# Between the loops of a two-layer decoder step: norms tile by tile, router logits as rows, shared pooling, value rows even/odd, copies dealt anew

## The chip, the cores and the metric

The kernel runs on one core of a Trainium2 chip. The metric is the device time of one execution in microseconds (us). Three runs of the kernel before took 1276.45, 1278.0 and 1280.06 us; the median is 1278.0.

## What is computed

One inference step of a two-layer decoder trunk, everything in float32: 256 prompt tokens and 8 samples of one token each, together 264 columns of 1024 channels.

```python
def rms_norm(x, g):
    y = xf * lax.rsqrt(jnp.mean(xf * xf, axis=-1, keepdims=True) + RMS_EPS) * g

# layer 0: attention; layer 1: causal pooling; each is followed by a mixture of experts
up = rms_norm(hp, attn_norm[a])
yp, newp = attn_prompt(up, w_qkv[a], q_norm[a], k_norm[a], w_o[a], rel_bias)   # 3 dilated windows, 16 heads
ys, news = attn_sample(us, caches, ...)       # keys and values of the caches at strides 1, 4, 16, and the new token

# pooling over windows 2, 4, 8, 16, of 256 channels each
parts.append(total / cnt[None, :, None] - uf[:, length - n_out:, sl])
y = jnp.einsum('bngc,gcf->bngf', z, w)
y = (y + bias) * scale

# mixture: 16 experts in 4 groups, best group, then its two best experts
gates = route(u, wgr, bgr, wer, ber)
a = jnp.einsum('td,edf->tef', ub, wg)
c = jnp.einsum('td,edf->tef', ub, wu)
hh = jax.nn.silu(a) * c * gb[:, :, None]
return jnp.einsum('tef,efd->td', hh, wd)
```

Besides y, the step returns the key and value caches moved on by one token: 8 samples times (128 + 512 + 2048) rows of keys and values, 176 MB that are read from and written to device memory.

## The kernel before

Each engine has its own hand-written instruction stream, and semaphores tie the streams together: the order of the work is the order in which the code is written. Activations lie with the channels on the partitions: `hT` (the residual stream) and `uT` (the normed input) are 8 tiles of 128x264.

The stages in order:

- Norm 0, then 72 tiles of q, k and v for three windows (a loop of three passes, L1053 for the matmuls), with the scores of the samples' cached keys beside it on DVE and GpSimd.
- The samples' attention over their cached values (L1097 for the cached rows, L1104 for the new token). `v_strided` brings the value rows of four samples in one 2 MB load for each window, twice: samples 0 to 3, then 4 to 7. The probabilities stand in `p_masked`, the samples of a pair share 32 output rows. The new token's q, k and v go through device memory (`qkvs_dram`) and come back by eight small loads of ACT (L655) and one more (L657).
- The prompt's attention, a loop over 16 heads; then the output projection (L1165), whose 8 tiles DVE adds to `hT` (L873, semaphore `wo_added`; PE's own is `wo_ready`).
- Norm 1 and router 0, then expert loop 0: eight rounds, one for each pair of experts. A round gathers the tokens of a pair (L1214), does gate and up (L1228) and down (L1254), and spreads the result back into `hT` (L1203, added by `add_spread`, L952).
- Norm 2, pooling, norm 3, router 1, expert loop 1, and the output turned back to rows.

A norm is `norm_root` on ACT (L290 squares all eight tiles in one instruction, L292 takes the root), `norm_sums` on PE (L285, 8 matmuls with ones) and `norm_apply` on DVE (L296 reciprocal, L298 eight products; `u_ready` is given after the last). In the listing each float32 matmul counts as two instructions. `router` on PE does the logits with tokens as output rows (L1175, with the bias as a matmul of one row, L1176), and turns `uT` to rows (L1182), which DVE and ACT copy out in halves (L887, L719); DVE then copies the logits (L890) and picks the experts (L894 to L946). GpSimd makes the selection matrices `pick` and `pick_gate` (L568, L576) by six comparisons each, of 128x64. Pooling is all DVE's (L981 to L995); PE multiplies (L1294, banks 1 and 2 in turn), DVE adds bias, scales and adds to `hT` (L1004, L1006).

**Queues.** SP issues the large transfers on one queue, q1: the weight loads of 2 MB (`expert`, L395; three for an expert), the value loads (L374), the bias loads of the heads (`bias_load`, L365), and the copies of the caches, cut into 1 MB pieces (`move`, L340), straight from device memory to device memory. It issues in the order of its code and waits on semaphores in between; `next_pair` in the expert loops waits for `gate_done`, `up_done` and `y_half`. ACT issues small transfers on q10, among them, after its last instruction of the attention loop, the router's weights `wr`:

```python
dma(wr[:, layer, :, 0:NG], router_group_w[layer].rearrange("(k p) g -> p k g", p=P)).then_inc(router_landed, 16)
dma(wr[:, layer, :, NG:], router_expert_w[layer].rearrange("(k p) g -> p k g", p=P)).then_inc(router_landed, 16)
```

These two lines stand in a loop over both layers (L695, L696): four transfers of 128x8 pieces each, of 16 bytes or of 64. The router biases (L697, L698) and the pooling's data (L701 to L705) follow on the same queue, and then, in ACT's own order, the squares of norm 1. PE's `router` waits for `router_landed`. GpSimd's own queue is q0.

## Time and profile before

| what | value |
|---|---|
| runs | 1276.45, 1278.0, 1280.06 us |
| the profiled execution | 1273.8 us, of which the span from first to last instruction is 1272.0 us |
| PE busy | 1142.9 us (90%) |
| DVE, ACT, GpSimd busy | 428.3, 224.4, 225.1 us |
| mean granted TensorE clock | 0.915 of full speed |
| moved by DMA | 462.64 MB, mean 364 GB/s; 89.5% of 16 engines' time by q1 |

The span is 1.8 us less than the time of the same execution, and that time is 4.2 us below the median of the three runs. Busy shares are averages over stages with different limits. All times in the sections below are us from the start of the span.

### The profile page before, as it was taken

How to read it: one execution, taken by the hardware profiler on the slowest of the kernel's cores; microseconds unless marked ns; L12 is line 12 of the kernel's file. 1: busy time of each engine (PE TensorE's matmuls, PEld its weight loads, DVE VectorE, ACT ScalarE, POOL GpSimd, SP SyncE). 2: the span in 40 equal slices, each digit the busy share in tenths (PEclk: the TensorE clock that was granted, in tenths of full speed). 3: DMA queues.
4: the chain of work that ended last, by engine and by line, in shares of the span. 5: the costliest groups of instructions: out<-in, count | busy, mean ns of one | idle time of the engine just before them, and what ended most of it. 6: DMA issues, size and time to landing. Idle time of an engine off the chain costs nothing.

```text
span 1272.0 us, 16186 instructions
## 1 busy us (share of the span) xinstructions
PE 1142.9 (90%) x5441; PEld 736.3 (58%) x5442; DVE 428.3 (34%) x843; ACT 224.4 (18%) x508; POOL 225.1 (18%) x484
## 2 busy tenths in 40 slices
PE   5999799999949899974999999999474999999998
PEld 2887688778822688863455455554353455545554
DVE  3356456755820466123111011112733111101113
ACT  1122122122110144111111111111001111111110
POOL 1014212411410122002022222210002022222210
PEclk9999899999957699975899999999665899999999
DMA  9999999999789988899999999999999699999996
GB/s 372 332 380 379 397 387 359 342 398 386 273 291 357 395 263 292 333 364 322 329 431 429 428 398 405 417 392 389 377 335 332 263 390 392 388 390 392 399 423 229
DMA packets 62931, 462.64 MB, mean 364 GB/s; under 512 B 12112, under 2 KB 20192, under 8 KB 47888
## 3 DMA queue, kind: packets, MB, share of 16 engines
q1 hardware_dynamic: 49136, 440.29, 89.5%
q0 software_dynamic: 5536, 18.88, 4.0%
q10 hardware_dynamic: 8232, 3.13, 1.0%
q8 instruction: 15, 0.25, 0.1%
q14 instruction: 12, 0.10, 0.0%
HBM read 455.19 MB, written 183.41 MB: 502 GB/s over the span
## 4 chain that ended last, share of the span: by engine, by line
PE 59%; DVE 7%; issue 3%; DMA 3%; ACT 1%; POOL 1%; ACTq 1%; POOLq 0%; DVEq 0%; SPq 0%
PE bank L1228 17%; PE bank L1214 11%; PE bank L1254 8%; PE bank L1203 5%; PE bank L1165 2%; PE bank L1097 2%; DMA region_a<-in_w_up_dram 2%; PE bank L1124 1%; PE bank L1132 1%; PE bank L1144 1%; PE bank L1175 1%; PE bank L285 1%; PE bank L1260 1%; PE bank L1104 1%; PE bank L1121 1%
## 5 line engine op out<-in xcount | busy, mean ns | idle before, releaser
L1053 PE MATMUL bank<-uT,ring_lo 128*128 128x264 f32 x1152 | 273.9, 392 | 8.5 <-DVE uT L298 6.0
L1053 PEld LDWEIGHTS bank<-uT,ring_lo 128*128 128x128 f32 x1152 | 218.0, 194 | 48.8 <-issue 9.7
L1214 PE MATMUL bank<-scratch 128*128 128x128 f32 (+1 forms) x768 | 149.3, 328 | 18.0 <-POOL scratch L568 18.0
L1214 PEld LDWEIGHTS bank<-scratch 128*128 128x128 f32 (+1 forms) x768 | 113.9, 204 | 50.6 <-POOL scratch L568 18.2
L783 DVE RECIPROCAL scratch<-scratch 128x264 f32<-128x264 f32 x48 | 86.5, 1802 | 112.0 <-ACT scratch L630 112.0
L1228 PE MATMUL bank<-ring_lo,scratch 128*64 128x512 f32 x512 | 117.5, 613 | 0.0
L1254 PE MATMUL bank<-ring_lo,scratch 128*64 128x512 f32 x512 | 113.4, 595 | 0.8 <-issue 0.8
L1228 PE MATMUL bank<-region_a,scratch 128*64 128x512 f32 x512 | 112.6, 592 | 0.9 <-DMA region_a<-in_w_up_dram 0.9
L959 DVE TENSOR_TENSOR scratch<-bank,scratch 128x512 f32<-128x512 f32 x16 | 11.1, 692 | 291.6 <-PE bank L1228 291.6
L553 POOL TENSOR_TENSOR small<-epsc 128x1 f32<-128x1 f32 x83 | 16.0, 195 | 387.4 <-PE bank L1260 334.8
L1228 PEld LDWEIGHTS bank<-region_a,scratch 128*64 128x64 f32 x512 | 37.0, 137 | 73.9 <-issue 73.9
L1228 PEld LDWEIGHTS bank<-ring_lo,scratch 128*64 128x64 f32 x512 | 36.3, 141 | 69.2 <-issue 67.5
L1254 PEld LDWEIGHTS bank<-ring_lo,scratch 128*64 128x64 f32 x512 | 35.8, 137 | 69.9 <-issue 69.9
L956 DVE COPY scratch<-bank 128x512 f32<-128x512 f32 x16 | 11.1, 691 | 191.4 <-PE bank L1214 191.4
L1203 PE MATMUL bank<-scratch 128*128 128x264 f32 x288 | 73.2, 397 | 1.0 <-ACT scratch L736 1.0
L952 DVE TENSOR_TENSOR hT<-bank,hT 128x264 f32<-128x264 f32 x144 | 61.8, 432 | 20.7 <-PE bank L1203 17.5
L1203 PEld LDWEIGHTS bank<-scratch 128*128 128x128 f32 x288 | 50.8, 190 | 24.3 <-issue 17.0
L490 POOL COPY region_a<-scratch 128x264 f32<-128x264 f32 x48 | 24.3, 507 | 196.2 <-DVE scratch L784 195.8
L576 POOL TENSOR_SCALAR scratch<-slot_no,scratch 128x64 f32<-128x64 f32 (+1 forms) x96 | 53.4, 573 | 0.0
L624 ACT ACTIVATE scratch<-bank 128x264 f32<-128x264 f32 x48 | 18.8, 391 | 158.9 <-PE bank L1053 158.9
L794 DVE TENSOR_TENSOR ring_lo<-ring_lo,scratch 128x1024 f32<-128x1024 f32 x24 | 42.0, 1749 | 11.5 <-POOL scratch L482 7.7
L557 POOL COPY scratch<-scratch 128x6 f32 x16 | 3.0, 189 | 218.8 <-issue 218.8
(220 smaller groups left out, 1206.4 us busy)
## 6 DMA issues: line engine op xcount, KB each, us to landing
out_dram<-in_cache_kv_w_dram SPq DMA_DIRECT2D x128, 1023.5 KB, 18.0
ring_lo<-in_w_gate_dram SPq DMA_DIRECT2D x32, 2048.0 KB, 12.0
region_a<-in_w_up_dram SPq DMA_DIRECT2D x32, 2048.0 KB, 15.2
ring_lo<-in_w_down_dram SPq DMA_DIRECT2D x32, 2048.0 KB, 16.1
ring_lo<-in_w_qkv_dram SPq DMA_DIRECT2D x18, 2048.0 KB, 17.0
out_dram<-in_cache_kv_w_dram SPq DMA_DIRECT2D x32, 1022.0 KB, 33.2
ring_lo<-in_cache_kv_w_dram POOLq DMA_DIRECT2D x24, 512.0 KB, 10.4
ring_lo<-in_cache_kv_w_dram SPq DMA_DIRECT2D x6, 2048.0 KB, 13.8
```

Source lines behind the costliest of these rows:

```text
L490: nc.gpsimd.tensor_copy(qk[:, g, n // KT, n % KT, :], zn[:, n % 4, :]).then_inc(zn_kept, 1)
L576: last = nc.gpsimd.tensor_scalar(pick_gate[0:n, b, at], slot_no[0:n, :], pair_at[0:n, 0, b, e:e + 1], pair_at[0:n, 1, b, e:e + 1], ALU.is_ ...
L783: chain(vec.reciprocal(zri[:, n % 2, :], zr[:, n % 2, :]))
L794: chain(vec.tensor_tensor(k_tile, k_tile, q_rep[b % 2][:, :], ALU.mult))
L952: vec.tensor_tensor(hT[:, m, :], spread_bank[m % 4][:, 0:T], hT[:, m, :], ALU.add).then_inc(spread_added, 1)
L1053: last = mm(z_bank[s % 4][:, 0:T], w[:, k, at:at + P], uT[:, k, :], start=(k == 0), stop=(k == KT - 1))
L1097: last = mm(bank[3 + a][rows, :], p_masked[:, b % 2, g, rows], slot(g)[:, at:at + 512], start=(half == 0 and g == 0 and b % 2 == 0), stop= ...
L1165: last = mm(bank[m % 2][:, 0:T], w[:, f % 4, m * P:(m + 1) * P], oT[:, f, :], start=(f == 0), stop=(f == KT - 1))
L1203: mm(spread_bank[m % 4][:, 0:T], y_pair[:, m * P:(m + 1) * P], place, start=True, stop=True).then_inc(spread, 1)
L1214: last = mm(bank[m // 4][:, m % 4 * P:(m % 4 + 1) * P], u_tok[0:sizes[b], b, m * P:(m + 1) * P], pick[0:sizes[b], b, :], start=(b == 0), s ...
L1228: last = mm(bank[2 + w][rows, :], u_slots[:, k, rows], weights[e][w][:, k, :], start=(k == 0), stop=(k == KT - 1))
L1254: last = mm(bank[4 + a][rows, :], hid[:, f, rows], weights[e][2][:, f, a * 512:(a + 1) * 512], start=(f == 0), stop=(f == FT - 1))
```

## The change

Line numbers in the diff's text are those of before unless they stand in a listing of the changed kernel.

- Norms: ACT squares one tile as soon as it is final (`wo_added`, `layer_added` and `pool_y_added` count tiles), PE sums tile by tile, DVE's products release tile by tile. `sq` and its bank differ by norm.
- Router: the logits come as 20 rows (weights `wr` stationary, `uT` moving), ACT adds the bias from `bcol`, PE turns them in three transposes. ACT copies all six halves of the turned `uT`. `pick` is made by one subtraction and one comparison, `pick_gate` by one product, for all 6 blocks at once.
- Pooling: GpSimd does windows 2 and 4, DVE 8 and 16 and the samples' part; the multiplications go in the order 4, 5, 0, 1, 2, 3, 6, 7 over four banks. Bias times scale is added to `hT` by ACT ahead; DVE has one instruction a tile.
- Samples' values: the loads bring the even samples, then the odd ones, so a load's four samples own four different blocks of 32 output rows; the loop over the halves of the channels is outside, and the new token's matmuls alternate between the two halves of the rows.
- `qkvs_dram` is laid out so that q and k return in one transfer.
- Copies: those between the two halves of value loads (five and two) go behind both, seven in a row; each pass of the head loop has one more; eight instead of four stand between and behind the three expert loads after the last head; 16 instead of 23 follow at `wo_ready`; of the 30 behind loop 0, 21 are woven into the loads of loop 1's first pair, three go into loop 1 and six behind it, with one that was in loop 0.

```diff
-                for n in (range(0, 5) if half == 0 else range(5, 7)):
-                    move(2, 0, n)
+            for n in range(7):
+                move(2, 0, n)
...
                     bias_load(r * 4 + b, b)
                     move(2, 6, r * 4 + b - 4)
+                move(2, 0, r + 9)
             for n in range(12, 16):
                 move(2, 6, n)
             sp.wait_ge(biased, H)
             expert(1, 1, 0)
+            move(1, 1, 0)
+            move(1, 1, 1)
             sp.wait_ge(qk_staged, PAIRS)
             sp.wait_ge(v_staged, PAIRS)
             expert(0, 0, 1)
+            move(1, 1, 2)
+            move(1, 1, 3)
             expert(1, 1, 1)
             for n in range(PIECES[1]):
-                move(1, 1, n)
+                move(1, 2, n)
             sp.wait_ge(wo_ready, KT)
-            expert(0, 0, 2)
-            expert(1, 1, 2)
-            for n in range(10, 13):
-                move(2, 0, n)
-            for b in range(2, 7):
-                for n in range(PIECES[1]):
-                    move(1, b, n)
+            for odd, batches in ((0, (3,)), (1, (4, 5, 6))):
+                expert(odd, odd, 2)
+                for b in batches:
+                    for n in range(PIECES[1]):
+                        move(1, b, n)
...
+            late = [(2, b, n) for b in range(1, 6) for n in range(IN_QKV, 16)]
+            next_pair(NP, rounds_at(0, NP), (late[0:2], late[2:4], late[4:6], late[6:9], late[9:12], late[12:21]))
...
             for n in range(PIECES[1]):
                 move(1, 7, n)
+            for move_args in late[21:27] + [(2, 7, 7)]:
+                move(*move_args)
             move(2, 0, 15)
             move(2, 7, 15)
...
         def norm_root(act_e, n, h_done, count):
-            act_e.wait_ge(h_done, count)
-            nc.scalar.activation(sq[:, :, :], hT[:], ACT.Square).then_inc(squares_ready, 1)
+            for i in range(KT):
+                act_e.wait_ge(h_done, count + i + 1)
+                k = POOL_ORDER[i] if n == 3 else i
+                nc.scalar.activation(sq[n][:, k, :], hT[:, k, :], ACT.Square).then_inc(squares_ready, 1)
...
-            dma(brow[:, :, 0:NG], router_group_b.rearrange("(a l) g -> a l g", a=1)).then_inc(router_landed, 16)
-            dma(brow[:, :, NG:], router_expert_b.rearrange("(a l) g -> a l g", a=1)).then_inc(router_landed, 16)
+            for layer in range(LAYERS):
+                dma(bcol[0:NG, layer:layer + 1], router_group_b[layer].rearrange("(g a) -> g a", a=1)).then_inc(bcol_landed, 16)
+                dma(bcol[NG:NR, layer:layer + 1], router_expert_b[layer].rearrange("(g a) -> g a", a=1)).then_inc(bcol_landed, 16)
+            ac.wait_ge(bcol_landed, 32 * LAYERS)
             ac.wait_ge(qk_staged, PAIRS)
...
+                for k in range(KT):
+                    pe.wait_ge(u_ready, n_norm * KT + k + 1)
+                    last = mm(bank[6][0:NR, 0:T], wr[:, layer, k, :], uT[:, k, :], start=(k == 0), stop=(k == KT - 1))
+                last.then_inc(logits_made, 1)
+                pe.wait_ge(logits_biased, layer + 1)
                 for b in range(3):
                     n = P if b < 2 else NS
-                    out = bank[6][0:n, b * NR:(b + 1) * NR]
-                    for k in range(KT):
-                        mm(out, uT[:, k, b * P:b * P + n], wr[:, layer, k, :], start=(k == 0), stop=False)
-                    last = mm(out, ones[0:1, 0:n], brow[:, layer, :], start=False, stop=True)
-                last.then_inc(logits_made, 1)
+                    last = nc.tensor.transpose(bank[7][0:n, b * NR:(b + 1) * NR], logitsT[0:NR, b * P:b * P + n], ident[0:NR, 0:NR])
+                last.then_inc(logits_turned, 1)
...
-        v_strided = [c[0].rearrange("(x b) (s d) w h e -> x w s b d (h e)", b=HALF, d=d)[:, 1, :, :, 0, :]
+        v_strided = [c[0].rearrange("(b x) (s d) w h e -> x w s b d (h e)", b=HALF, d=d)[:, 1, :, :, 0, :]
...
-                    for b4 in range(HALF):
-                        b = half * HALF + b4
-                        rows = slice(b // 2 * 2 * H, (b // 2 + 1) * 2 * H)
-                        for a in range(2):
+                    for a in range(2):
+                        for b4 in range(HALF):
+                            rows = slice(b4 * 2 * H, (b4 + 1) * 2 * H)
```

SP's queue from the last head to expert loop 0, before (L395 are the expert loads, L340 the copies, L365 the last bias load's line):

```order
L340 DMA out_dram<-in_cache_kv_w_dram 16x16376 x4
L395 DMA ring_lo<-in_w_gate_dram 128x4096
L395 DMA region_a<-in_w_up_dram 128x4096 x2
L340 DMA out_dram<-in_cache_kv_w_dram 16x16352 x4
L395 DMA ring_lo<-in_w_down_dram 128x4096 x2
L340 DMA out_dram<-in_cache_kv_w_dram 16x16376 x3
L340 DMA out_dram<-in_cache_kv_w_dram 16x16352 x20
```

The same place in the changed kernel (L405 are the expert loads, L350 the copies):

```order
L350 DMA out_dram<-in_cache_kv_w_dram 16x16376 x4
L405 DMA ring_lo<-in_w_gate_dram 128x4096
L350 DMA out_dram<-in_cache_kv_w_dram 16x16352 x2
L405 DMA region_a<-in_w_up_dram 128x4096
L350 DMA out_dram<-in_cache_kv_w_dram 16x16352 x2
L405 DMA region_a<-in_w_up_dram 128x4096
L350 DMA out_dram<-in_cache_kv_w_dram 16x16352 x4
L405 DMA ring_lo<-in_w_down_dram 128x4096
L350 DMA out_dram<-in_cache_kv_w_dram 16x16352 x4
L405 DMA ring_lo<-in_w_down_dram 128x4096
L350 DMA out_dram<-in_cache_kv_w_dram 16x16352 x12
```

Between the first expert load and the wait for the projection (behind the third load and its copies) four copies have become eight; behind that wait 23 have become 16.

ACT's stream at the same place, in the changed kernel (L726 to L738 are its transfers, L301 the squares of norm 1):

```order
L707 ACTIVATE uT<-bank 128x128 x2
L726 DMA wr<-in_router_group_w_dram 128x8x4
L727 DMA wr<-in_router_expert_w_dram 128x8x16
L726 DMA wr<-in_router_group_w_dram 128x8x4
L727 DMA wr<-in_router_expert_w_dram 128x8x16
L729 DMA bcol<-in_router_group_b_dram 4x1
L730 DMA bcol<-in_router_expert_b_dram 16x1
L729 DMA bcol<-in_router_group_b_dram 4x1
L730 DMA bcol<-in_router_expert_b_dram 16x1
L734 DMA region_a<-in_pool_w_dram 128x8x256
L736 DMA region_a<-in_c_inv_count_dram 128x256 x4
L301 ACTIVATE scratch<-hT 128x264 x8
```

The four `wr` transfers stand where they stood; the two bias transfers have become four, with a wait for their landing behind them, and the squares follow that wait.

## Rows read from the trace of the kernel before

**Rows 1.** The page: granted TensorE clock, DMA share and GB/s in 40 slices.
```profile
PEclk9999899999957699975899999999665899999999
DMA  9999999999789988899999999999999699999996
GB/s 372 332 380 379 397 387 359 342 398 386 273 291 357 395 263 292 333 364 322 329 431 429 428 398 405 417 392 389 377 335 332 263 390 392 388 390 392 399 423 229
```

**Rows 2.** Chain of waits, the gathers that open a round: start us, us, what.
```profile
593.91 15.06 PE bank L1214 x48
...
1017.91 8.44 PE bank L1214 x48
...
1052.54 8.44 PE bank L1214 x48
```

**Rows 3.** Windows: span, engines' busy us, then PEclk, DMA share, GB/s.
```profile
514.00:526.00 12.00, 11.47 (x75) 10.08 (x74) 1.12 (x2) 1.21 (x4) 0.00 (x0) 1.00 1.01 426
565.00:615.00 50.00, 33.25 (x139) 24.12 (x140) 12.05 (x61) 6.65 (x9) 10.64 (x30) 0.54 1.00 337
1010.00:1045.00 35.00, 35.00 (x174) 17.47 (x175) 5.52 (x12) 5.73 (x8) 7.35 (x20) 1.00 0.94 395
```

**Rows 4.** Timeline of SP's queue: start us, us of issuing, engine, line, what.
```profile
381.80 7.35 SPq L374 DMA_DIRECT2D ring_lo<-in_cache_kv_w_dram  x3
...
451.49 0.38 SPq L365 DMA_DIRECT2D ring_lo<-bias_by_distance  x1
...
510.68 0.36 SPq L395 DMA_DIRECT2D ring_lo<-in_w_gate_dram  x1
...
548.67 14.43 SPq L340 DMA_DIRECT2D out_dram<-in_cache_kv_w_dram  x23
...
1225.82 3.73 SPq L340 DMA_DIRECT2D out_dram<-in_cache_kv_w_dram  x6
```

**Rows 5.** Timeline of ACT and its queue after the last head.
```profile
519.64 17.10 ACTq L695 DMA_DIRECT2D wr<-in_router_group_w_dram  x1
...
542.06 2.38 ACTq L703 DMA_DIRECT2D region_a<-in_c_inv_count_dram  x4
...
548.29 1.96 ACT L290 ACTIVATE scratch<-hT 128x2112 f32<-128x2112 f32 x1 [29.30 <-DVE hT L873]
```

**Rows 6.** DMA queues in 519.7 to 536.7 (two rows), then in 538.6 to 541.9.
```profile
q1 hardware_dynamic: 334, 7.27, 106.5%
q10 hardware_dynamic: 264, 0.00, 0.9%
...
q10 hardware_dynamic: 3261, 0.14, 61.9%
```

**Rows 7.** Chain of waits, the samples' values.
```profile
374.17 14.59 PE bank L1097 x48
388.76 13.72 PE bank L1104 x24
402.48 14.07 PE bank L1097 x48
```

**Rows 8.** Timeline of norms, router and pooling.
```profile
574.14 0.20 DVE L890 COPY scratch<-bank 128x40 f32<-128x40 f32 x1
...
886.99 1.96 ACT L290 ACTIVATE scratch<-hT 128x2112 f32<-128x2112 f32 x1 [4.41 <-DVE small L971]
...
915.34 1.28 DVE L1000 COPY region_a<-bank 23x512 f32<-23x512 f32 x2
...
929.33 6.68 PE L285 MATMUL bank<-scratch,ones 128*128 128x264 f32 x16 [3.11 <-ACT scratch L290]
...
936.56 1.80 DVE L296 RECIPROCAL rstd<-rstd 128x264 f32<-128x264 f32 x1 [9.28 <-ACT rstd L292]
```

**Rows 9.** Groups by line on GpSimd: busy us, mean ns of one.
```profile
L568 POOL TENSOR_SCALAR scratch<-slot_no,scratch 128x64 f32<-128x64 f32 (+1 forms) x96 | 40.1, 442 | 0.7 <-issue 0.3
...
L529 POOL COPY scratch<-region_a 128x768 f32 (+1 forms) x8 | 6.6, 826 | 0.0
```

More of the change, by code:

```diff
@@ L112, in build @@
         wr = sb("wr", [P, LAYERS, KT, NR])
-        brow = sb("brow", [1, LAYERS, NR])
+        bcol = sb("bcol", [NR, LAYERS])
+        shift = sb("shift", [P, KT])
         rstd = sb("rstd", [P, 2, T])
@@ L969, in experts @@
                 for half in range(2):
-                    add_spread(end + layer, half)
-                vec.memset(small[:, 62:63], 0.0).then_inc(layer_added, 1)
+                    add_spread(end + layer, half, layer_added)
             norm_apply(dve, chain, 1, FFN_G[0])
@@ L978, in _ @@
             norm_apply(dve, chain, 2, POOL_G)
-            dve.wait_ge(u_ready, 3)
+            dve.wait_ge(u_ready, 3 * KT)
             dve.wait_ge(pool_landed, 16 * 7)
             chain(vec.memset(ext[:, :, :, 0:PAD], 0.0))
-            for gi, win in enumerate(POOL_WINDOWS):
+            for gi in range(4):
+                win = POOL_WINDOWS[gi]
+                if gi < 2:
+                    if gi == 0:
+                        dve.wait_ge(state_summed, 1)
+                    us = uT[:, 2 * gi:2 * gi + 2, SEQ:]
+                    chain(vec.tensor_tensor(zs_tmp, bank[0][:, 2 * gi * NS:(2 * gi + 2) * NS].rearrange("p (k b) -> p k b", k=2), us, ALU.add))
+                    vec.scalar_tensor_tensor(out=pool_z[:, 2 * gi:2 * gi + 2, SEQ:], in0=zs_tmp, scalar=1.0 / win, in1=us,
+                                             op0=ALU.mult, op1=ALU.subtract).then_inc(pooled, 1)
+                    dve.wait_ge(pooled, gi + 1)
+                    continue
                 u2 = uT[:, 2 * gi:2 * gi + 2, 0:SEQ]
@@ L1287, in _ @@
                     last.then_inc(pool_turned, 1)
-            for m in range(KT):
+            for n, m in enumerate(POOL_ORDER):
                 gi, ft = m // 2, m % 2
-                pe.wait_ge(pooled, gi + 1)
-                if m >= 2:
-                    pe.wait_ge(pool_y_added, m - 1)
+                pe.wait_ge(pooled, max(gi, 1) + 1)
+                if gi < 2:
+                    pe.wait_ge(pooled_pool, gi + 1)
+                if n >= 4:
+                    pe.wait_ge(pool_y_added, n - 3)
                 for ct in range(2):
-                    last = mm(bank[1 + m % 2][:, 0:T], pw[:, 2 * gi + ct, ft * P:(ft + 1) * P], pool_z[:, 2 * gi + ct, :], start=(ct == 0), stop=(ct == 1))
+                    last = mm(pool_bank[n % 4][:, 0:T], pw[:, 2 * gi + ct, ft * P:(ft + 1) * P], pool_z[:, 2 * gi + ct, :], start=(ct == 0), stop=(ct == 1))
                 last.then_inc(pool_y_ready, 1)
```

204 lines of the change are left out of this document (110 added, 94 removed).

## The prediction

> **What bounds the kernel now.** I read the slices of the page first. TensorE is busy nearly everywhere and its granted clock falls from full (2.4 GHz) to half (1.2 GHz) only between the big loops; the DMA engines stand at 9 tenths in nearly every slice too [rows 1]. So there are two lines close to each other: a chain on PE, and one queue of 462 MB. The chain of waits shows PE's side: a round of an expert loop lasts 1052.54 - 1017.91 = 34.63 us, matmul after matmul [rows 2]. Nothing in the change touches that. The first round of a loop is slower, its gather 15.06 us instead of 8.44, because the engine waited ahead of it and the clock is at half [rows 2]. The windows give the price of a transfer on q1: 2 MB loads alone go at 426 GB/s, 4.9 us each; 1 MB copies alone at 337 GB/s, 3.1 us each [rows 3]. In a round of loop 1 the DMA share is 0.94, so a tenth more there would already be seen [rows 3].
>
> The third view is the one that decides: ACT's small transfers of the router's weights. The four carry 4 x 1024 pieces of 16 or 64 bytes. ACT stood 17.10 us in the issue of the third [rows 5], while q1 was busy. In those 17 us the DMA engines took 264 records of q10 beside 334 of q1; when q1 had run empty they took 3261 of q10 in 3.3 us [rows 6]. So a piece of q10 passes for about each piece of q1, and since one of q1 is 16 or 64 KB, the small pieces only get through in a hole of q1. Before, there is such a hole: the three loads and four copies issued from 510.68 are 3 x 4.9 + 4 x 3.1 = 27.1 us of work, and the next come out just ahead of 548.67, 37 us later [rows 4]. The squares of norm 1 start at 548.29, at once when DVE's last addition is done [rows 5]: the hole hides the small transfers completely, by a few us.
>
> **The change, part by part.**
>
> *Copies and the hole.* The same place now has three loads and eight copies: 39.5 us of work against the same 37 us to the projection's end, then 2 loads and 16 copies more, 59.4 us. And the queue does not start empty. From the last value load on, all of this stands on q1 ahead of the next hole: 8 loads (w_o 2, experts 6) 39.2 us, 53 copies (7, 3, 12, 3, 4, 8 and 16) 164.3 us, 12 bias loads of 384 KB, 1.2 us each at these rates (an estimate), 14.4 us: 218 us. When does it start? The values' half 1 was issued from 381.80, behind five copies [rows 4]; now those copies are gone, the first load goes out when the first third of half 0 is done, some 4 to 7 us after 374, and three loads of 5 us with 2.7 us of latency end near 396. So q1 runs dry at 396 + 218 = **614**. There is no hole at the projection in between: it would take 15 us less of work.
>
> The squares of norm 1 stand on ACT behind the four `wr` transfers, behind the new wait for `bcol`, which is on the same q10 behind them, and behind seven transfers more. After 614: 2 us for what is left of the pieces (at the rate of 3261 in 3.3), 1.5 for the biases' landing, about 4 for seven issues (four took 2.38 [rows 5]): squares at 621.5. That is 73 us after 548.29. The unknown is small holes: between 606 and 622 for the dry point.
>
> *Norm and router.* Squares tile by tile, sums beside them: PE's clock is at half after so long a wait, so eight sums take 6.7 us as in the slow case of before [rows 8], from 621.9 to 628.6; root 0.5, reciprocal 1.8, the first product 0.4; eight logit matmuls of the same shape, 6.7; bias 0.5, three turns 1.2, with their semaphores 640. DVE's copy of the logits stood at 574.14 [rows 8]. So this chain is 92 us from the squares' old start instead of 26, **+66**; of it the rewritten norm and router give back about 7. From there to the gather, nothing changes but `pick`: six comparisons of 442 ns [rows 9] against two instructions of 384 elements. By the copy of 768 elements in 826 ns [rows 9] they take 0.5 us each, by the comparison's slope (64 elements in 442) 1.7 each: -1.6 to +0.8, taken as 0. The clock of round 0 is at half as before. A stall of 0.9 us at round 1's up weights goes, since q1 is empty. Loop 0 ends **65 us** later.
>
> *Values of the samples.* 14.59 + 13.72 + 14.07 us now [rows 7]. The new order lets two to four blocks run side by side; at 426 GB/s three loads are 14.6 us, one of the three steps of now; I take -18 for the stage, between -10 and -21. It is not in the sum: the end of the stage after next is set by q1, which is never empty. The bias load of head 4 has 10 copies and 3 loads ahead of it, 46 us from 396, and lands at 443; head 4, at 451.49 before [rows 4] and now due at 433, waits. What PE gains there, it waits for here.
>
> *From loop 0 to loop 1* [rows 8]. Squares and sums overlap the additions: the root comes 4 us sooner. Pooling on DVE alone ended at 915.34, 17 us after the products; now DVE has windows 8 and 16, about 10.5 us, and GpSimd nine instructions of 512 elements, between 0.7 us each (by its copies) and 2 (by its comparisons), 6 to 18 us. Taken 14 for both together: -3, between -7 and +2. From 915.34 to the reciprocal at 936.56 there were 21 us: copies, eight outputs through two banks, all squares, all sums. Now the last two outputs (3.8 at half clock), an addition, a square, a sum, the root: 6, so -15. The router -8. In all **-29**, between -22 and -36. Twenty-one copies woven between the next loads: 6 x 4.9 + 21 x 3.1 = 94 us from the last round's gate, about 864; that is done at 958, and every load before it. With the queue empty that early the loads of pair 1 find it free. Three copies more in rounds of loop 1, 3.1 us each against 0.06 x 34.6 = 2 us of air in a round, use slack that the next rounds give back: nothing.
>
> *The end.* Behind the last down loads, issued just ahead of 1225.82, there were six copies; now 13 [rows 4]. The six were through 8 us before y was ready; seven more are 21 us, and y's stores stand behind them on q1: **+10**, between +6 and +14.
>
> Sum against the profiled execution: 1272.0 + 65 - 29 + 10 = 1318, and 1.8 us around it make 1320. The median of the runs lies 4.2 above that execution's 1273.8: **1324**.
>
> A rule weighed here. The rows show one piece of q10 for one of q1 [rows 6]. The Trainium skill, DMA: Bandwidth & Descriptors, section on queues, rings and completion order, says that an engine takes turns between queues by packets of typically 9 to 17 descriptors. By that rule 260 pieces an engine would be through in 15 to 29 turns, during two or three loads, and the 73 us would be 0. The trace does not agree with it for these pieces, so the sum goes by the rows; the rule's outcome is the first rival.
>
> For pooling, the Trainium skill, GPSIMD Engine Reference, section on elementwise side by side, gives 2.6 cycles an element for two inputs at 1.2 GHz, which would be 1.1 us for 512; no row here shows it.
>
> **Rivals.**
>
> 1. *ACT's transfers get through*: several pieces a turn, or q1 runs dry for 2 us ahead of the projection's end. The margin is the point from which it decides: q1 must have over 37 us of work left at the last head. For it: before, a hole of this kind just sufficed, and 2 us of it are enough. Against it: [rows 6], and that I count 15 us more than needed. Then loop 0 starts earlier than before: -6 (18 less the wait of head 4), -4 for the norm, -8 for the router, -1 for the stall; -29; +10: 1272 - 38 = 1234, in the median **1240**. The 15 us are a tenth of what I sum up from 396 on, so the count itself can fail. Chance 0.26.
> 2. *Half a stall*: part of the engines finish their pieces sooner, the loop starts some 25 us late: about **1278**. For it only that 16 engines need not run alike. Chance 0.03.
> 3. *Pooling on GpSimd becomes the bound of its stage*: nine instructions of 2 us, 18 instead of 14, and the sums, the squares and the router behind them late by a clock at half; the gap then gives -17 instead of -29, on top of the stall: **1336**. For it: GpSimd's small comparisons [rows 9]. Chance 0.07.
>
> Forecast itself: 0.64. A measurement of this kernel tells 0.3%, about 4 us. Slower than that: 0.64 + 0.07 + 0.01 of the half stall = 0.72; same 0.01; faster 0.26 + 0.01 = 0.27. The forecast's own range, by the bounds above, is 1300 to 1346. Rival 1 holds more than 2 in 10, so the range has to reach to it: from 1236, which leaves out its lower part, to 1346, which leaves out some of rival 3; it holds about 8 in 10.
>
> **What would show it.** In the timeline ACT must stand in the issue of its third and fourth router transfers for tens of us, and its first square of norm 1 must start near 620, long after the projection's last matmul, near 540. The slices must show PE empty for two of them there and DMA near zero just after 614. The squares to reciprocal of norm 3 must be near 6 us from the last pooled output. At the end SP's last copies must land after y is ready. If the squares of norm 1 start within 5 us of the projection's end, the forecast is wrong and the time is near 1240; if PE's wait is as said but the total is not, the gap or the tail is mis-sized.

## The result and the profile after

| | before | changed |
|---|---|---|
| runs | 1276.45 to 1280.06 us, median 1277.58 (4) | 1315.54 to 1318.96 us, median 1318.26 (4) |
| profiled execution: span, time | 1272.0, 1273.8 us | 1317.0, 1318.79 us |
| mean granted clock of TensorE | 0.915 | 0.897 |

The changed kernel is slower: ratio 1.0312, 95% interval 1.029 to 1.0333. Below are PE's busy tenths, the granted clock, the DMA share and GB/s of its page, in 40 slices of 32.9 us; the last three answer to [rows 1].

```profile
PE   5999799999868699501599999999866999999994
PEclk9999899999866799855789999999875999999997
DMA  9999999999789999996049999999996699999998
GB/s 372 328 384 373 392 359 369 375 397 357 275 285 345 357 353 372 407 352 203 1 181 393 392 393 392 390 392 394 395 415 218 287 427 404 417 408 392 392 424 290
```

PE has a 0 and a 1 from 560 to 626, where it had none before; the DMA engines are full until about 606 and then stand at 0 for the slice from 626 to 659. PE's hole comes first and the DMA's follows it: something waited for the queue to end.

ACT and its queue in the changed kernel after the last head (start us, us, engine, line, what), against [rows 5]:

```profile
518.04 57.22 ACTq L726 DMA_DIRECT2D wr<-in_router_group_w_dram  x1
...
575.29 33.33 ACTq L727 DMA_DIRECT2D wr<-in_router_expert_w_dram  x1
608.65 0.51 ACTq L729 DMA_DIRECT2D bcol<-in_router_group_b_dram  x1
609.19 3.31 ACTq L730 DMA_DIRECT2D bcol<-in_router_expert_b_dram  x1
...
614.31 0.39 ACTq L734 DMA_DIRECT2D region_a<-in_pool_w_dram  x1
...
618.05 2.61 ACT L301 ACTIVATE scratch<-hT 128x264 f32<-128x264 f32 x8 [100.67 <-issue]
```

ACT stood 57.22 us in the issue of the third router transfer and 33.33 in that of the fourth, where it had stood 17.10 and 3.46. DVE's last addition of the projection had begun at 546.22; the squares began at 618.05 instead of 548.29.

The DMA queues of the changed kernel (records, MB, share of 16 engines), first beside the copies alone, 575 to 605, with the line of all packets ahead, then in 545.5 to 549:

```profile
DMA packets 570, 9.89 MB, mean 330 GB/s; under 512 B 419, under 2 KB 419, under 8 KB 419
q1 hardware_dynamic: 303, 9.88, 98.4%
q10 hardware_dynamic: 267, 0.01, 0.5%
...
q1 hardware_dynamic: 36, 0.64, 54.8%
q10 hardware_dynamic: 1098, 0.05, 19.9%
```

In 30 us of copies 267 records of q10 passed beside 303 of q1. Of those 303 only 151 carry data (65,408 bytes each); the other 152 are records of 4 bytes, the 419 small ones less the 267 of q10. So q10 gets 0.9 of a record for each record of q1, much as in [rows 6], or 1.8 for each that carries data. In the 3.5 us of the second window 1098 passed, since some engines had run out of q1's work there. The shares of so short a window count each record whole where it starts. By the time that each record took, q1 held all 16 engines until 546.5, then 12.3, 7.9, 9.7, 14.0 and 14.4 of them in the five half microseconds up to 549.

Where the time went, by four marks (us from the start of each span; the difference is what the stage before the mark cost more):

| from ... to | before | changed | more |
|---|---|---|---|
| start to squares of norm 1 | 548.29 | 618.05 | +69.8 |
| squares of norm 1 to gather of loop 0 | 45.6 | 33.2 | -12.4 |
| gather of loop 0 to root of norm 2 | 299.0 | 293.8 | -5.2 |
| root of norm 2 to gather of loop 1 | 82.3 | 60.4 | -21.9 |
| gather of loop 1 to the end | 296.8 | 311.6 | +14.8 |

The sum is +45.1, the spans' difference 45.0. The marks of the changed kernel, from its chain of waits (start us, us, what), with two from the samples' values:

```profile
381.15 14.76 DMA ring_lo<-in_cache_kv_w_dram
...
430.72 13.91 issue
...
651.22 15.06 PE bank L1256 x48
...
945.01 0.49 ACT rstd L303
...
1005.40 15.06 PE bank L1256 x48
```

The value stage gives 18.6 us: ACT's first exponential comes at 407.73 instead of 426.31. But head 4 waits 13.91 us ahead of 446.49, where it had 451.33, and its bias landed at 444.6; the last head is 1.6 us earlier than before, and nothing more is left of the stage.

In the gap the pooling's adds on GpSimd (POOL) and DVE lie side by side; after 965 DVE is alone:

```profile
951.65 1.04 POOL L613 TENSOR_TENSOR region_a<-region_a 128x512 f32<-128x512 f32 x1
...
952.77 1.54 POOL L615 TENSOR_TENSOR region_a<-region_a 128x512 f32<-128x512 f32 x1
...
953.22 4.32 DVE L1036 TENSOR_TENSOR region_a<-region_a 128x512 f32<-128x512 f32 x3
...
965.92 0.69 DVE L1038 TENSOR_TENSOR region_a<-region_a 128x512 f32<-128x512 f32 x1
```

At the end, SP's queue, against the last line of [rows 4], which had x6; the stores of y were issued there at 1267.20:

```profile
1257.18 8.13 SPq L350 DMA_DIRECT2D out_dram<-in_cache_kv_w_dram  x13
1298.54 1.54 SPq L473 DMA_DIRECT2D out_dram<-scratch  x2
```

The thirteen copies landed from 1276.07 to 1313.89, one each 3.15 us. The stores, issued from 1298.54 on, landed but for one signal of their semaphore only between 1313.17 and 1316.57.

### The profile page after: what moved, and what is told of

The parts are those of the page before. It is cut to its first block, busy times and chain, and to the rows that moved or that the text cites. A ratio compares the mean times of both kernels' runs of the same rounds, so it can differ in the third digit from the quotient of the medians.

```text
span 1317.0 us, 15949 instructions
## 1 busy us (share of the span) xinstructions
PE 1115.2 (85%) x5371; PEld 716.2 (54%) x5372; DVE 418.4 (32%) x817; ACT 236.4 (18%) x554; POOL 190.6 (14%) x366
## 4 chain that ended last, share of the span: by engine, by line
PE 59%; ACTq 8%; DVE 6%; issue 4%; DMA 4%; POOL 1%; ACT 1%; POOLq 0%; DVEq 0%
PE bank L1270 17%; PE bank L1256 11%; PE bank L1296 9%; PE bank L1245 5%; ACTq L726 4%; PE bank L1096 4%; ACTq L727 3%; DMA out_dram<-scratch 2%; PE bank L1166 1%; DVE ring_lo L838 1%; PE bank L1174 1%; PE bank L1302 1%; PE bank L1186 1%; DMA ring_lo<-in_cache_kv_w_dram 1%; PE bank L294 1%
## 5 line engine op out<-in xcount | busy, mean ns | idle before, releaser
L567 POOL TENSOR_TENSOR small<-epsc 128x1 f32<-128x1 f32 x99 | 19.2, 196 | 427.9 <-PE bank L1302 338.5
L294 PE MATMUL bank<-scratch,ones 128*128 128x264 f32 x64 | 18.5, 452 | 72.3 <-ACT scratch L301 72.3
L1270 PEld LDWEIGHTS bank<-ring_lo,scratch 128*64 128x64 f32 x512 | 36.5, 142 | 69.8 <-issue 68.1
L294 PEld LDWEIGHTS bank<-scratch,ones 128*128 128x128 f32 x64 | 14.4, 229 | 77.0 <-ACT scratch L301 72.8
L656 ACT ACTIVATE scratch<-bank 128x264 f32<-128x264 f32 x48 | 18.7, 390 | 158.8 <-PE bank L1096 158.8
```

The source lines that it names most:

```text
L294: last = nc.tensor.matmul(norm_bank[n][:, 0:T], ones[:], sq[n][:, k, :], start=(i == 0), stop=(i == KT - 1))
L1270: last = mm(bank[2 + w][rows, :], u_slots[:, k, rows], weights[e][w][:, k, :], start=(k == 0), stop=(k == KT - 1))
```

## The experiments

Theory A: a small transfer on q10 gets one piece in for each piece of q1, so that ACT stands in the issue until q1 runs dry. Theory B: what is new on ACT and in the norm and router (the wait for `bcol`, the logits as rows) costs the time. Theory C: loop 0 could not start earlier, since its weights stand behind the same copies.

### e1: the router's transfers on SP's queue

```diff
 # SP, behind the 16 copies of the head loop
+for layer in range(LAYERS): sp.dma_start(wr[...], ...) x2
+for layer in range(LAYERS): sp.dma_start(bcol[...], ...) x2
 sp.wait_ge(biased, H)
 # ACT
-for layer in range(LAYERS): dma(wr[...], ...) x2
-for layer in range(LAYERS): dma(bcol[...], ...) x2
```

> The changed kernel with the four wr and four bcol transfers issued by SP on q1, in order behind the 16 copies of the head loop, instead of by ACT on q10. Theory A (ACT's small transfers on q10 starve beside a full q1): the pieces cost q1 about 4 us once, ACT is free, the squares of norm 1 end at the projection's last addition, near 547 instead of 620.7, and the gather that opens loop 0 starts near 575 instead of 651.22 (26 us from root to gather as now). -76 us, some 5 back because the loads of round 1 stand behind copies that end near 616: total about 1247. Theory B (the rewritten norm and router are what is slow, or their wait for bcol): the pieces are not the cause, ACT stands as long, 1318. Theory C (the loop would wait for its weights behind the same copies anyway): squares early, but round 1 waits for its weights until about 650, total 1290 or more.

Measured: 1260.24 us (1259.19 to 1260.45), ratio to before 0.9871 (0.9854 to 0.9887). Eight transfers on another queue take 58 us off the changed kernel, with norm, router and wait for `bcol` as they are: B falls. But it is 13 us above what A forecast. ACT's timeline in this run:

```profile
520.56 24.78 ACTq L736 DMA_DIRECT2D region_a<-in_c_inv_count_dram  x4
545.37 9.67 ACTq L737 DMA_DIRECT2D region_a<-in_state_pool_dram  x1
555.07 8.40 ACTq L738 DMA_DIRECT2D region_a<-in_c_state_sum_dram  x1
563.52 2.61 ACT L301 ACTIVATE scratch<-hT 128x264 f32<-128x264 f32 x8 [46.74 <-issue]
```

The next in the line are the pooling's data, also small pieces, and they starve too. The squares are 17 us late by them; the gather of loop 0 starts at 596.69. C falls in its strong form too: the next round follows 43.1 us later (639.78), as undisturbed as the first round of loop 1 (43.6).

### e2: four copies there instead of eight

```diff
 expert(1, 1, 0)
-move(1, 1, 0); move(1, 1, 1)
 ...
 expert(0, 0, 1)
-move(1, 1, 2); move(1, 1, 3)
 expert(1, 1, 1)
-move(1, 2, n)   # 4
+move(1, 1, n)   # 4
 sp.wait_ge(wo_ready, KT)
-expert(0, 0, 2), 4 copies, expert(1, 1, 2), 12 copies
+expert(0, 0, 2), expert(1, 1, 2), 20 copies
```

> The changed kernel with the deal of copies of before between the last head and the projection's end: 4 copies instead of 8 ahead of the wait for the projection, both loads of w_down directly behind it and then 20 copies instead of 16. ACT's transfers stay on q10. Theory A: q1 runs dry near 534, 12 us ahead of the projection's end, the hole is wide enough for 4096 pieces (3261 took 3.3 us), the squares of norm 1 start at the projection's end near 547, the gather near 575. The 20 copies end near 624, so the loads of round 1 come later than in the run with SP's transfers, by 10 us: total 1245 to 1262. Theory of turns by 9 to 17 descriptors, or any in which the number of copies ahead is not the cause: no change, 1318.

Measured: six runs of 1256.96, 1263.36, 1266.71, 1297.37, 1303.84 and 1318.18 us. No other kernel here has such a spread. The profile is that of 1303.84:

```profile
540.58 2.65 ACTq L723 DMA_DIRECT2D wr<-in_router_expert_w_dram  x1
...
546.18 0.40 ACTq L730 DMA_DIRECT2D region_a<-in_pool_w_dram  x1
546.60 30.81 ACTq L732 DMA_DIRECT2D region_a<-in_c_inv_count_dram  x4
...
604.79 2.62 ACT L301 ACTIVATE scratch<-hT 128x264 f32<-128x264 f32 x8 [88.30 <-issue]
```

A hole opens, but narrower than forecast. A had q1 dry near 534, 12 us ahead of the projection's end; the last of the four copies landed at 543.20, and the 16 engines did not run dry together: q1 held 16 of them until 536, 7.5 in the microsecond from 537, and three to one from 539 to 543. The router's transfers are all accepted by 543.26 and those of `bcol` by 544.86. Then ACT waits for `bcol` to land until 546.18, and q1 has been filled again from 545.32: this time the pooling's data miss the hole and starve for 58 us. Before, the last of them were issued at 542 to 545, ahead of 547.82. So the wait for `bcol`, 1.3 us at the edge of a hole, may matter in this kernel; no run takes it out of this one. The profile shows one side of the race; that the three shortest executions are those in which the data got through is inferred from it, since only this one has a trace. The expectation (1245 to 1262) holds for one of six, so the run shows that the number of copies ahead moves the time, and not that four are enough.

### e3: eight copies there in the kernel before

```diff
-for n in range(PIECES[1]): move(1, 1, n)
+for b in range(1, 3):
+    for n in range(PIECES[1]): move(1, b, n)
 sp.wait_ge(wo_ready, KT)
 ...
-for b in range(2, 7): ...
+for b in range(3, 7): ...
```

> The kernel before with one change: four of the copies that stand behind the projection are issued ahead of the wait for it, eight there instead of four. Number of transfers, bytes and everything else as before. Theory A: q1 ran dry at 540.3 and would now run dry at 552.5, after the projection's end at 547.8, so the hole closes; ACT's third and fourth router transfers wait until q1 runs dry at about 634; squares of norm 1 near 641 instead of 548: total about 1278 + 85 to 93, that is 1363 to 1371. If some engines still run dry for a moment the pieces pass in part, but the issue stays blocked: same result. Rival (the changed kernel's other parts are the cause: norm, router, bcol): 1278, plus or minus 3.

Measured in one run: 1366.09 us beside 1276.53 for before, +90. In the trace:

```profile
525.89 70.27 ACTq L696 DMA_DIRECT2D wr<-in_router_group_w_dram  x1
596.18 36.19 ACTq L697 DMA_DIRECT2D wr<-in_router_expert_w_dram  x1
...
639.35 1.96 ACT L290 ACTIVATE scratch<-hT 128x2112 f32<-128x2112 f32 x1 [114.16 <-issue]
```

This is the cleanest of the runs: nothing is new in it but the place of four transfers, and it costs 90 us, with the squares within 2 us of the forecast.

### e4: the biases earlier

```diff
 # ACT, ahead of its transfers of the new token's q, k and v
+for layer in range(LAYERS): dma(bcol[...], ...) x2
 ...
-for layer in range(LAYERS): dma(bcol[...], ...) x2
 ac.wait_ge(bcol_landed, 32 * LAYERS)
```

> The changed kernel with only the four bcol transfers issued earlier, by ACT ahead of its transfers of the new token's q, k and v; the wait for their landing stands where it stood. Theory A: ACT still stands in the issue of wr until q1 is dry near 610; what goes is the issue and landing of bcol, 608.65 to 614.31 in the trace, so the squares start 4 to 6 us earlier: 1312 to 1315. Rival (the new wait for bcol is what holds ACT): squares near 548, 1250 or less.

Measured in one run: 1309.41 us, 9 less than the changed kernel, forecast 3 to 6 less.

```profile
571.62 34.98 ACTq L730 DMA_DIRECT2D wr<-in_router_expert_w_dram  x1
606.72 2.61 ACTq L734 DMA_DIRECT2D region_a<-in_pool_w_dram  x1
...
612.63 2.61 ACT L301 ACTIVATE scratch<-hT 128x264 f32<-128x264 f32 x8 [98.12 <-issue]
```

The squares are 5.4 us earlier, as A has it; with the waits for `wr` in place the wait for `bcol` is worth no more. The rest of the 9 lies elsewhere: from the gather of loop 0 to that of loop 1 this run took 350.5 us and the changed kernel 354.2. Of these 3.7 us 3.1 lie between the reciprocal of norm 3 and the gather (26.0 us against 29.1), where the router's logit matmuls ran at another clock. First this run, then the changed kernel:

```profile
972.72 3.72 PE L1214 MATMUL bank<-uT,wr 128*20 128x264 f32 x16 [3.03 <-DVE uT L309]
...
978.82 6.62 PE L1214 MATMUL bank<-uT,wr 128*20 128x264 f32 x16 [3.03 <-DVE uT L309]
```

The granted clock was 1.00 from 971.9 to 981.9 here, and 0.66 from 978 to 988 in the changed kernel. It is not the edit: e11, in effect the changed kernel once more, also has 3.72 and 26.0, and took 1315.48 us. Beside that run e4 gains 6.1. Why the clock differs between such runs is not shown.

### e5: the pooling's data on SP's queue too

```diff
 # SP, ahead of the last pair's loads in loop 0
+sp.dma_start(pw, ...); 4 x inv_count; state; state_sum
 # ACT
-ac.wait_ge(qk_staged, PAIRS); ac.wait_ge(v_staged, PAIRS)
-dma(pw, ...); 4 x inv_count; state; state_sum
```

> On top of e1_router_on_sp: the seven transfers of the pooling's data, in whose issue ACT stood for 24.78, 9.67 and 8.40 us there and so held the squares back until 563.52, are issued by SP on q1 as well, ahead of the last pair's loads in loop 0. Theory A (every small transfer of ACT beside a full q1 starves, not only the router's): ACT has nothing to issue between the attention and norm 1, the squares end at the projection's last addition near 547, the gather of loop 0 starts at 575 instead of 596.69. The loads of round 1 stand behind copies that end at 616 and cost some 4 us: 1260.2 - 21.7 + 4 = 1242. Rival (loop 0 cannot start much earlier because its weights are not there): the gather starts early but rounds 0 and 1 wait for loads, total 1255 or more.

Measured: 1250.1 us (1249.23 to 1250.85), ratio to before 0.9789 (0.9773 to 0.9806). That lies between the forecast, 1242, and the rival's 1255. The gather of loop 0 starts at 577.57, 19 us earlier than in e1; only 10 of them arrive at the end. The 2nd gather is no longer whole in the chain, the third starts here:

```profile
577.57 15.06 PE bank L1254 x48
...
663.40 8.44 PE bank L1254 x48
```

That is 85.8 us, where two undisturbed rounds (596.69 to 674.41 in e1) take 77.7: 8 us of waiting for the loads of round 1, which stand behind the copies. So C is right in a small part: of the 73.7 us by which this gather is earlier than in the changed kernel it takes back 8.

### e6: six copies at the end instead of thirteen

```diff
-next_pair(NP, ..., (..., late[12:21]))
+next_pair(NP, ..., (..., late[12:27] + [(2, 7, 7)]))
 ...
-for move_args in late[21:27] + [(2, 7, 7)]:
-    move(*move_args)
```

> On top of e5_pool_data_late: the seven copies that the change put behind loop 1's last loads go behind the copies of the gap before loop 1, so that six stay at the end as before. Theory (the stores of y stand behind 13 copies on q1): they cost 14.8 us at the end, from the gather of loop 1 to the span's end 311.6 against 296.8; with six left this is 297 again, and in the gap the seven fit into the 15 us in which q1 is empty plus the slack of the loads: -12 to -15 against e5. Rival (the copies cost the same wherever they are, because q1 is the bound): less than 5 us, the loads of loop 1's round 1 come late by what the end gains.

Measured: 1233.97 us (1232.48 to 1235.09), ratio 0.9668 (0.9652 to 0.9684). From the gather of loop 1, now at 932.65, to the end it takes 298.0 us; in e5 it was 311.0. The seven copies cost 13.0 us at the end, and no cost of them shows where they are now. The other 3 of the 16 us (12 to 15 were forecast) lie ahead of loop 1, mostly ahead of its copies' new place, and are not from this edit.

### e7: value rows in pairs again

The view of the value rows and PE's two loops as before; copies as in e6.

```diff
-for a in range(2):
-    for b4 in range(HALF):
-        rows = slice(b4 * 2 * H, (b4 + 1) * 2 * H)
+for b4 in range(HALF):
+    b = half * HALF + b4
+    rows = slice(b // 2 * 2 * H, (b // 2 + 1) * 2 * H)
+    for a in range(2):
```

> On top of e6_tail: only the samples' value rows as before (a load brings a batch's four samples in order, pairs share 32 output rows, the two halves of channels inside). Theory (the stage's 18.6 us are given back at head 4, whose bias lands at 444.6 behind ten copies and three loads): head 0 comes some 15 us later, head 4 at the same time, the projection ends within 2 us of e6: total the same, within 3 us. Rival (the even and odd rows are worth their 18 us): 12 to 18 us slower than e6.

Measured in one run: 1240.33 us, 6.4 above e6, between the theory and the rival. Head 0 comes 18.7 us later (424.77 against 406.03), head 4 4.9 later, which was forecast as nothing, and the projection's last addition 1.3 later (546.26 against 544.93), within the 2 forecast. What I had left out is that q1 starts the second half of the values later as well, so that everything behind them moves:

```profile
576.84 15.06 PE bank L1253 x48
...
601.55 32.78 DMA ring_lo<-in_w_gate_dram
634.37 6.00 PE bank L1267 x13
```

Round 1 waits for its gate weights until 634.37, and the third gather starts at 664.44, 6.1 us later than in e6 (658.38). Another 1.8 us come in the router before loop 1, whose logit matmuls took 6.64 us here and 5.41 in e6, a matter of the granted clock (0.66 against 0.83 in those 10 us) as in e4.

### e8: pooling on DVE alone

```diff
-if layer: mix_narrow()          # GpSimd
-for gi in range(4):             # DVE: gi < 2 only the samples' part
+for n, gi in enumerate((2, 0, 1, 3)):
-pe.wait_ge(pooled_pool, gi + 1)
```

> On top of e6_tail: GpSimd does nothing in the pooling, DVE does windows 8, 2, 4, 16 in that order, so that the multiplications come in the same order. Theory (DVE and GpSimd slow each other: a 128x512 addition of DVE takes 1.41 to 1.44 us while GpSimd works and 0.69 alone): DVE's pooling ends 16.8 us after the products as before, against 17.0 in the changed kernel: total the same, within 2 us, and every 128x512 addition at 0.69. Rival (sharing is worth what GpSimd takes over, two windows or 6.8 us of DVE's time): 5 to 7 us slower than e6.

Measured in one run: 1233.65 us against 1233.97: no difference. Three adds of DVE in this run take 2.15 us, in the changed kernel, above, 4.32:

```profile
880.02 2.15 DVE L1030 TENSOR_TENSOR region_a<-region_a 128x512 f32<-128x512 f32 x3
```

From the reciprocal of norm 2 to the gather of loop 1 it is 59.7 us here and 58.1 in e6. Sharing with GpSimd is worth 1.6 us at most in that stage, and nothing in the total.

### e9: six copies from the value stage to elsewhere

```diff
-for n in range(7):
-    move(2, 0, n)
+move(2, 0, 0)
 ...
-with sp.Fori(4, NP) as p: ..., ((2, 7, p + 7),), (), ()))
+with sp.Fori(4, NP) as p: ..., ((2, 7, p + 7),), (), ((2, 0, p - 1),)))
+for n in range(1, 3): move(2, 0, n)
```

> On top of e6_tail: six of the seven copies between the value loads and the loads of w_o go elsewhere, four into rounds 4 to 7 of loop 1 and two to the end (eight there). Theory (head 4 waits for its bias, which stands on q1 behind ten copies and three loads): with six fewer, 18 us less, the bias lands near 427 and head 4 starts at 433 instead of 444.9; the gather of loop 0 starts near 563 instead of 575.24; q1 is dry at 600 instead of 618, so the wait of round 1, 5.4 us, goes too. The copies in loop 1 cost 0 to 3 us. Total 1216 to 1220. Rival (the moved copies only move the wait, into loop 1 or the end, since q1 is nearly full everywhere): 1228 or more.

Measured: 1223.96 us (1223.09 to 1227.67), ratio to before 0.9586 (0.955 to 0.9622), the fastest kernel here, and again between the forecast (1216 to 1220) and the rival (1228 or more). Head 4's exponential is at 431.44 instead of 444.89, 13.5 us earlier, right behind head 3, and the gather of loop 0 starts at 558.47, 16.8 us earlier than in e6. Of that 10 us arrive: loop 1 starts 13.8 earlier (918.85), and from there to the end it is 303.6 us instead of 298.0, a loss of 5.5 where I had 0 to 3. Two of the copies stand at the end, and four in rounds of loop 1. The wait of round 1, which was to go, stayed: two rounds take 84.3 us, where undisturbed ones take 77.7. And 1.8 us go in the router before loop 1, again with its matmuls at 6.62 us against 5.41.

### e10: e9 with the value rows in pairs

> On top of e9_heads: the samples' value rows as before, as in e7_rows_paired. There q1 gave most of the stage's 18.6 us back and the rows were worth 6. Theory: with the bias there in time the whole stage counts, so paired rows are 12 to 18 us slower than e9. Rival (the head loop is held by q1 all the same): 6 us or less.

Measured in one run: 1238.72 us, 14.8 above e9, as forecast (12 to 18). Head 0 comes 20.2 us later and head 4 19.8 later (451.24 against 431.44). The gather of loop 0 comes 20.0 later, and 6 of these are given back because round 1 then does not wait for its loads (78.1 us for two rounds against 84.3). The same edit that was worth 6 us in e7 is worth 15 here: the difference between the two is six transfers on a queue.

### e11 and e12: small pieces in the copies

```diff
-rearrange("b (n x y) -> b n x y", n=n, x=16)          # changed kernel
+rearrange("b (n x y) -> b n x y", n=n, x=64)          # e11
+rearrange("b (n a x y) -> b n x a y", n=n, a=4, x=16) # e12
```

> The changed kernel with one edit: the 1 MB copies are cut into 64 pieces of 16 KB instead of 16 of 64 KB; same bytes, same number of transfers. Theory (q10 gets one piece in for each piece of q1, whatever its size): beside copies q10 passed 9 to 11 pieces a us of which one for each of q1's; with pieces of 16 KB q1 makes 21 to 26 a us and q10 as many, 2 to 4 times as now beside copies. ACT's third router transfer is accepted by 550 instead of 575, the fourth by 595 instead of 608.6, the squares start 5 to 15 us earlier: 1303 to 1313. If the copies themselves go slower in small pieces the end of q1 moves and the total with it. Rival (turns by bytes or by time): q10's pieces beside copies stay at 9 to 11 a us, the third is accepted at 575, 1318.

e11 gave 1315.48 us, but its trace shows every copy still in pieces of 65,408 or 65,504 bytes: the edit did nothing to the transfers, and the run says nothing on the question. It serves as a repeat of the changed kernel.

> The edit that e11_small_pieces did not achieve (its trace shows the copies still in pieces of 64 KB, since neighbouring pieces follow one another in memory): the changed kernel with each 1 MB copy as 16 times 4 pieces of 16 KB, dealt so that one piece does not continue the one before. Same bytes. Theory (one piece of q10 for each piece of q1, whatever its size): from 575 to 605 the changed kernel passed 245 pieces of q10 beside 250 of q1's copies, 8 a us; now q1 shows pieces of 16 KB, 20 a us, and q10 as many, 17 to 21 a us. The third router transfer is accepted by 550, the fourth before 600, the squares start 5 to 15 us earlier than 618: 1303 to 1313, if a copy still takes 3.1 us. If a copy takes longer in small pieces, q1 ends later and the total may be above 1318, with q10's rate up all the same. Rival (turns by bytes or by time): q10 stays at 8 a us while q1 shows 16 KB pieces.

e12 gave 1315.22 us. The queues from 575 to 605, then ACT:

```profile
DMA packets 1645, 9.78 MB, mean 326 GB/s; under 512 B 1049, under 2 KB 1049, under 8 KB 1049
q1 hardware_dynamic: 747, 9.75, 93.7%
q10 hardware_dynamic: 898, 0.04, 1.9%
```

```profile
515.97 33.04 ACTq L726 DMA_DIRECT2D wr<-in_router_group_w_dram  x1
549.04 38.44 ACTq L727 DMA_DIRECT2D wr<-in_router_expert_w_dram  x1
587.51 0.57 ACTq L729 DMA_DIRECT2D bcol<-in_router_group_b_dram  x1
588.11 19.64 ACTq L730 DMA_DIRECT2D bcol<-in_router_expert_b_dram  x1
```

At nearly the same GB/s q1 makes 747 records instead of 303 (596 with data instead of 151), and q10 898 instead of 267. That is 30 of q10 a us, where 17 to 21 were forecast; it is 1.2 for one of q1's records against 0.9 before, and 1.5 against 1.8 for one with data. So q10's rate goes, within about a third, with the number of q1's records and not with their bytes or time; the rival, no change, falls. The third transfer is accepted at 549.04 and the fourth ends its wait at 587.5, as forecast. But ACT now stood 19.64 us in the next small transfer, and the squares came at 615.16, 2.9 us earlier where 5 to 15 were forecast, since all of q10's pieces together still do not pass before q1 is dry. The total is 2 us above the range forecast and the same as e11's: by time, smaller pieces bring nothing here.

## Why the prediction was right

Forecast 1324 us, measured 1318.26; the range was 1236 to 1346, the forecast's own 1300 to 1346. The deciding step held by its mechanism: e1 and e3 move the cause in both directions and the time follows by -58 and +90 us. How far the hole would be from opening was not right, and there the outcome was nearer to the other side than the text says. Point by point:

- *Copies and the hole.* q1 dry at 614, squares at 621.5: measured 612.33 (the last copy's landing) and 618.05. The value loads landed at 395.9, forecast 396; head 4's bias at 444.6, forecast 443. The margin was not right. I counted 15 us of work more than needed to close the hole. The projection ended and the next load was issued at 546.22; the seventh copy landed at 547.79, the eighth at 552.90, and from 546.5 the first engines were out of work: 1098 pieces passed by 549. So the hole was closed by some 7 us on the last engine and not at all on the first. "2 us of it are enough" in rival 1 did not come out either: half of the engines were free at the deepest point and some for 2.5 us, and the third transfer was not accepted. e2 shows the same from the other side: all eleven transfers and the wait for `bcol` have to pass. The chance of 0.26 for rival 1 was not too high.
- *Norm and router.* -7 was forecast, -12.4 measured. The logit matmuls took 3.72 us, the time of full clock, where I had 6.7 at half; in the gap before loop 1 they did take 6.62. The selection matrix takes 0.83 and 1.22 us instead of six comparisons.
- *Values.* -18 for the stage, given back at head 4: -18.6, and 1.6 left at the last head. e9 and e10 show the stage worth 15 us where the bias is there in time. The size was right and so was the place where it is lost.
- *From loop 0 to loop 1.* -29 forecast, -27.1 measured with the stall that went. Its parts were less good: the pooling's -3 came out as +0.3, the -15 behind it as -12.6, the router's -8 as -9.5. I took -3 for the shared pooling; the root to the pooling's end is 22.7 us (967.75 - 945.01) and was 22.5 (915.34 - 892.87), so nothing is gained. The term that failed is DVE's 10.5 us for windows 8 and 16, which fits 0.69 us an addition: beside GpSimd three take 4.32, and in e8, without GpSimd, 2.15. The Trainium skill, SBUF — State Buffer, section SBUF: two separate sides, says that an operation of DVE with two SBUF inputs and one of GpSimd that reads SBUF hold the shared ports in turn, each for its whole length. The trace agrees in the main: 0.69 alone, 1.44 a piece beside GpSimd, and GpSimd's own 1.04 with DVE on short work and 1.54 beside DVE's additions; one of each alone would be 1.73 in turns, a little more than was measured. I had not weighed that rule; rival 3 named a price for GpSimd and not for DVE. The gain of the gap is from the squares tile by tile (from the pooling's end to the reciprocal 8.6 us instead of 21.2) and the router (29.1 instead of 38.6).
- *The end.* +10 forecast, between 6 and 14; measured +14.8, just outside. Seven copies of 3.15 are 22.1 us, and the slack was 8.2 (1267.20 - 1258.99 before). My 21 - 8 is 13, and I then wrote 10: the sum was shaded down with no row for it. e6 measures the seven alone at 13.0.
- The rule of the Trainium skill that I weighed, turns of 9 to 17 descriptors (DMA: Bandwidth & Descriptors, section Queues, rings and completion order), does not hold for these pieces: with q1's data in pieces of 64 KB and of 16 KB q10 got 0.9 and 1.2 records for one of q1's. I had also priced it wrongly. 15 to 29 turns need as many turns of q1 between them, and a piece of 64 KB holds an engine for 3.1 us; beside copies that is 46 to 90 us (an estimate from the page's figure and this duration), not two or three loads. So as a ground for "the 73 us would be 0" the rule was not sound.

The errors of terms cancel. The gather of loop 0 was forecast 66 us later and was 57.3: 9 less, of which 3.4 are the squares and 5.4 norm and router. The gap took back 3 less than forecast, and the end cost 5 more. The sum for the profiled execution, 1318 us of span, is thereby within 1 us of the measured 1317.0, and that closeness is luck. Of the 5.7 us by which the forecast lies above the median 4.2 were added because the profiled execution of before stood that far below its median; the changed kernel's stands 0.5 above its own.

## What to carry to other kernels

Read a small transfer beside a full queue by its number of pieces. The router's 4096 pieces of 16 and 64 bytes cost 3 to 4 us in a hole of the big queue; here, without one, they lasted as long as the queue, and the engine that issued them stood still with them. Before copies are dealt into a hole because it looks idle, look which other queue lives on that hole: here four copies cost 90 us. Count a hole by its last engine: the 16 do not run dry together. A stage is worth what the queue lets through: the same edit was worth 6 or 15 us, by six transfers behind which the next load stood, and in the changed kernel 1.6 of its 18.6 us were left at the last head.

## What was not expected of the hardware

- An engine can be held in issuing a transfer, and by what the runs show that goes by pieces and not by transfers. With 2048 pieces of the router accepted, the third transfer stood. In e1, behind 1024 pieces of `pool_w` and one `inv_count` transfer, the second `inv_count` took 4.46 us to issue, the third 8.14 and the fourth 10.96. Before, beside an empty q1, all seven transfers of the pooling's data were issued between 541.64 and 545.41 with none of them landed before 547.00, so seven at a time are not too many. How many pieces fit was not measured by itself. In e1 SP stood 18.75 us in the issue of one `wr` transfer on its own q1.
- Copies of 1 MB take about the same 3.1 us in pieces of 64 KB and of 16 KB: 9.88 and 9.75 MB in the same 30 us.
- In e2 one kernel ran between 1257 and 1318 us. A time that spreads by 5% on one core can be a race for a hole in a queue.
- 3 us of difference between two runs of what is in effect one kernel (changed and e11) can be one stage at a lower granted clock: its 16 matmul records took 6.62 us against 3.72.
